# Moving the eight S5 half units to other iterations of the two loops over tiles

### Which function is being tuned?

```python
def hybrid_layer(x, c, r0, s0_re, s0_im, ...):
    h = rms_norm(x, norm1_g) * (1 + sc1) + sh1
    q, k, v, g, u, gate_r, gate_s = jnp.split(h @ w_in, ...)
    ret, r_new = retention(rotary(q), rotary(k), v, r0)          # chunks of 128 tokens
    ret = rms_normalize(ret) * silu(g)
    ssm, s_re, s_im = s5(u, s0_re, s0_im, ...)                   # diagonal complex scan
    ssm = gelu(ssm)
    ssm = ssm * sigmoid(ssm @ w_glu)
    merged = sigmoid(gate_r) * (ret @ w_br) + sigmoid(gate_s) * (ssm @ w_bs)
    x = x + gt1 * (merged @ w_out)
    h2 = rms_norm(x, norm2_g) * (1 + sc2) + sh2
    x = x + gt2 * (square(relu(h2 @ w_up)) @ w_down)
    return x, r_new, s_re, s_im
```

### What does the change do?

Half units were begun in iterations 5, 7, 9, 11, 13, 15, 17, 19 and ended in 7 to 21. They are now begun in 6, 8, 11, 13, 16, 18, 20, 22 and ended in 8, 10, 13, 15, 18, 20, 22, 24. Loop one has five starts and four ends in place of six and five. The loads of half units 2 to 7 move along, by 0 to 3 iterations; those of 0 and 1 stay in iteration 5. Seven of the eight w_up loads move from iteration 22 to 25. Waits that guard shared banks and buffers follow.

```diff
+        S_IT = [6, 8, 11, 13, 16, 18, 20, 22]
         def s_begun(it):
-            return (it - 5) // 2 if it % 2 == 1 and 5 <= it <= 19 else None
+            return S_IT.index(it) if it in S_IT else None
         def s_ended(it):
-            return (it - 7) // 2 if it % 2 == 1 and 7 <= it <= 21 else None
+            return s_begun(it - 2)
...
                     else:
                         e.wait_ge(r_rt, 2 * NT - 1 + hh)
+                        if s_begun(16) is not None:
+                            e.wait_ge(s_Dc, 2 * s_begun(16) + 1 + hh)
+                            e.wait_ge(s_a, 2 * s_begun(16) + 1 + hh)
...
-                if s == 3:
+                if s == 2:
                     e.wait_ge(e_y, 1)
...
-                    e.wait_ge(s_y, 6)
+                    e.wait_ge(s_y, 4)
                     e.tensor_copy(out=SpD, in_=SD).then_inc(e_Sp, 1)
...
-                if it == 22:
+                if it == 25:
                     e.wait_ge(s_gl, 16)
...
                     for k in range(1, 8):
                         load_wup(k)
...
-                for s, t in ((2, 8), (3, 10), (4, 13), (5, 14)):
+                for s, t in ((2, 9), (3, 11), (4, 14), (5, 16)):
                     if T == t:
                         load_U8(s)
...
                 if it == 17:
-                    load_U8(6)
                     load_ssm(1)
                     store_ret(15)
+                if it == 19:
+                    load_U8(6)
...
-                    load_U8(7)
...
                 if it == 21:
+                    load_U8(7)
+                if it == 22:
                     load_ssm(2)
...
-                if it == 22:
+                if it == 24:
                     e.wait_ge(s_f, 40)
                     e.dma_start(out=o_ssp, in_=SL.rearrange("p c g -> p (c g)")).then_inc(d_ssp, 16)
```

More of the change, by code:

```diff
@@ L850, in gate_s @@
                         e.wait_ge(r_gs, NT)
-                    if s_begun(16 + T) is not None:
+                    if T >= 1 and s_begun(16 + T) is not None:
                         e.wait_ge(s_Dc, 2 * s_begun(16 + T) + 1 + hh)
@@ L941, in pe_program @@
                     e.wait_ge(p_cr, 1)
-                    e.wait_ge(s_gl, 2 * s_ended(17) + 1)
+                    if s_ended(17) is not None:
+                        e.wait_ge(s_gl, 2 * s_ended(17) + 1)
                     retT_1(16, 4)
```

### What did one profiled run look like?

One profiled execution on the slowest core, in us unless ns is written; L12 is line 12 of the kernel. 1 busy time (PEld: TensorE's weight loads), 2 busy tenths in 40 slices (PEclk: granted clock), 3 DMA queues, 4 the chain that ended last, 5 costly groups with the idle time before them and its releaser, 6 DMA issues.

```text
span 1323.3 us, 32028 instructions; the slowest of 8 cores (1305.6 to 1323.3 us)
## 1 busy us (share of the span) xinstructions
PE 1086.9 (82%) x12388; PEld 795.5 (60%) x12388; DVE 515.3 (39%) x1020; ACT 387.1 (29%) x874; POOL 327.2 (25%) x415
## 2 busy tenths in 40 slices
PE   0138793688887869999899997399999999999994
PEld 0115461365554557788788876177776677776662
DVE  3823342565665634434344432023332223332222
ACT  1014452354454422334334333012221112221110
POOL 5854552632632351303111252000000000000000
PEclk9968896988787878889899999599999999999998
DMA  9991475894773296238943359611212111212101
GB/s 168 174 165 48 103 156 102 154 168 116 136 184 69 73 170 151 77 113 165 231 140 117 111 123 212 145 57 57 90 64 72 57 57 57 96 58 73 56 25 40
DMA packets 141651, 146.72 MB, mean 111 GB/s; under 512 B 64264, under 2 KB 103816, under 8 KB 141472
## 3 DMA queue, kind: packets, MB, share of 16 engines
q1 hardware_dynamic: 102000, 99.06, 24.7%
q0 software_dynamic: 39504, 45.63, 23.4%
HBM read 151.83 MB, written 38.43 MB: 144 GB/s over the span
## 4 chain that ended last, share of the span: by engine, by line
PE 61%; DMA 11%; POOL 9%; DVE 7%; issue 6%; ACT 2%; SPq 2%; another core or an unknown queue 1%; DVEq 0%; POOLq 0%; ACTq 0%
PE PS L1003 18%; PE PS L988 16%; PE PS L840 5%; POOL arena L502 4%; DMA arena<-w_in 4%; PE PS L879 3%; PE PS L857 3%; DMA arena<-w_down 3%; PE PS L588 2%; PE PS L568 2%; PE PS L907 2%; PE PS L749 1%; PE PS L750 1%; DMA arena<-w_bs 1%; POOL arena L1895 1%
## 5 line engine op out<-in xcount | busy, mean ns | idle before, releaser
L1003 PE MATMUL PS<-arena 128*128 128x512 bf16 x1088 | 243.8, 385 | 28.9 <-DMA arena<-w_down 28.9
L988 PEld LDWEIGHTS PS<-arena 128*128 128x128 bf16 x4352 | 244.4, 98 | 3.9 <-issue 0.4
L988 PE MATMUL PS<-arena 128*128 128x128 bf16 x4352 | 245.9, 219 | 0.3 <-issue 0.3
L1003 PEld LDWEIGHTS PS<-arena 128*128 128x128 bf16 x1088 | 106.9, 99 | 158.3 <-issue 37.6
L2004 POOL TENSOR_TENSOR arena<-arena 128x1 f32<-128x1 f32 x17 | 9.3, 550 | 505.9 <-DVE arena L1794 505.9
L1787 DVE TENSOR_TENSOR arena<-PS,arena 128x1024 f32<-128x1024 f32 x17 | 20.8, 1224 | 245.0 <-PE PS L1003 245.0
L1051 ACT ACTIVATE arena<-PS,arena 128x128 bf16<-128x128 bf16 x256 | 93.0, 478 | 62.3 <-PE PS L541 62.1
L1270 ACT ACTIVATE arena<-arena 128x1024 bf16<-128x1024 f32 x17 | 18.0, 1057 | 317.5 <-DVE arena L1790 317.5
L1262 ACT ACTIVATE arena<-PS 128x512 bf16<-128x512 f32 x136 | 77.4, 593 | 108.1 <-PE PS L988 67.2
L1762 DVE TENSOR_TENSOR arena<-arena 128x512 bf16<-128x512 bf16 x136 | 56.3, 424 | 95.9 <-ACT arena L1262 94.9
L568 PE MATMUL PS<-arena 128*128 128x512 bf16 x272 | 80.9, 465 | 14.6 <-DMA arena<-w_in 12.0
(11 more groups left out here) (187 smaller groups left out, 1563.0 us busy)
## 6 DMA issues: line engine op xcount, KB each, us to landing
arena<-xin SPq DMA_DIRECT2D x34, 512.0 KB, 4.5
arena<-w_ada POOLq DMA_DIRECT2D x96, 128.0 KB, 6.7
arena<-k_rot SPq DMA_DIRECT2D x17, 512.0 KB, 5.7
x1d<-arena SPq DMA_DIRECT2D x17, 512.0 KB, 3.4
arena<-x1d SPq DMA_DIRECT2D x17, 512.0 KB, 4.7
yout<-arena SPq DMA_DIRECT2D x17, 512.0 KB, 3.0
arena<-w_in POOLq DMA_DIRECT2D x32, 256.0 KB, 14.4
arena<-w_up POOLq DMA_DIRECT2D x8, 1024.0 KB, 32.5
```

What stands on the lines that cost most here:

```text
L988: ins = e.matmul(bank(2 + i % 4)[:, fi * 128:(fi + 1) * 128], lhsT=wup[k][:, f * 128:(f + 1) * 128], rhs=hT2[T % 2][:, k, :], start=k == 0 ...
L1003: ins = e.matmul(bank(6 + hf), lhsT=hid2[T % 2][:, f, :], rhs=wdn(f)[:, hf * 512:(hf + 1) * 512], start=i == 0, stop=i == 31)
```

### What were the times without the change?

| what | value |
|---|---|
| time, median of 3 runs | 1326.08 us (1324.4 to 1326.22) |
| profiled execution, its own time | 1324.96 us |
| its span, slowest core | 1323.3 us (the cores: 1305.6 to 1323.3 us) |
| PE busy | 1086.9 us, 82% |
| DVE, ACT, POOL busy | 515.3, 387.1, 327.2 us |

### What did the forecast say?

In loop one PE was taken as the busiest engine, stopping where data comes late. Gains of 7.8 + 11 less losses of 2 and 2 gave about 15 us less: 1311 us, range 1297 to 1325.

### Did it help?

The kernel now needs 1.6% more time.

| what | before | changed |
|---|---|---|
| time, median of 4 runs each | 1326.15 us | 1349.99 us |
| ratio changed to before | | 1.0162, 95% interval 1.0116 to 1.0209 |
| profiled execution, its own time | 1324.96 us | 1350.18 us |
| its span, slowest core | 1323.3 us | 1348.5 us (core 2) |
| spans of all cores | 1305.6 to 1323.3 us | 1324.9 to 1348.5 us |

The change costs 24 us where 15 us of gain were forecast.

The account below looks back on a forecast made before the run.

Parts of the forecast that it names:

- The wait for half unit 4's input, 7.8 us, goes whole: Loop one, iteration 13: PE's 7.8 us stop for half unit 4's reordered input vanishes, as transfers get two iterations, not none.
- Of the 20.6 us for half unit 0, 11 go: Loop one, iteration 5: starting half unit 0 one iteration later gains 11 of PE's 20.6 us stop; full DMA follows.
- One half unit moved to loop two costs about what it saves, a loss of 2 us: A half unit costs about the same in either loop; moving one from loop one to loop two loses 2 us.
- The price of 11.4 us for a pair of iterations: Loop two: a pair with one start and one end takes 43.1 us, one without 31.7, so a half unit costs 11.4.
- The w_up burst moves from 22 to 25 and holds up the small transfers there as it did before, 2 us more: Loop two: small transfers are held up in 25 as before; PE's 5.6 us wait for hTd moves and may grow by 2.
- The strongest way to slower, 1331 us: Main case against a gain, about 1331 us; slower by over 0.2% was given a chance of 0.13.
- three roads: Early stop only moves to the full DMA stretch; GpSimd reaches iteration 16's w_br loads later; w_up burst lowers undisturbed iterations' clock.

### Why was the prediction wrong?

The main cause of the measured loss is a collision that the change makes in passing. It moves seven w_up loads (a burst of 7 MB as stored, issued within 5.7 us by GpSimd) from iteration 22 to 25. In 26, SyncE issues eight small gathers that bring the last unit's S5 output back for a matrix product in 27. With the burst 9 us ahead of them the gathers take 42.94 us to issue in place of 5.33, PE waits 36.4 us, and iteration 27 lasts 52.4 in place of 15.8 us. Moving the burst alone, in the kernel before, gave the same wait (34.0 us) and 1360.79 us against 1331.8, 2.3% slower. The changed kernel with the burst in 28 had no such wait and took 1327.37 us, 0.4% faster than before; with the seven loads spread over 25 to 31 it took 1318.22 us, 0.9% faster.

The steps of the prediction, one by one:

- *The wait for half unit 4's input, 7.8 us, goes whole.* (A half unit is an eighth of the prompt's S5 branch.) Right: there is no such wait left.
- *Of the 20.6 us for half unit 0, 11 go.* Right in mechanism, the size roughly so: the page of the changed kernel has 13.1 us left, in another core than the page before. Over the eight cores a median of 20.6 us became 12.1, so 8.5 went, and in core 0 it was 10.6. The load comes no sooner: its last transfer on the chain landed at 224.6 us before and at 226.4 us in the changed kernel. PE does one more iteration in the meantime and then meets it. The full DMA stretch behind did not take the gain back: from 230 to 280 us PE did 41.89 us of work in place of 37.23.
- *One half unit moved to loop two costs about what it saves, a loss of 2 us.* Wrong in size. Loop one got 20.6 us shorter from 5 to 17, of which the two waits are 15.3 us by the two pages, so the half unit gave back about 5 us. In loop two, iterations 19 to 27 took 164.6 us in the changed kernel and 146.8 us in the kernel before with only its burst moved to 25: 17.8 us more. The net loss is about 12.5 us in place of 2. The price of 11.4 us for a pair of iterations was near: iterations 20 and 21 of the changed kernel took 44.1 us together, and so did 22 and 23, against 31.7 us for a pair without S5 work: 12.4 us. (The pair that the prediction read, 20 and 21 before, holds a scan and an end, not a start; the pair with a start before, 19 and 20, took 44.1 us.) The count was what failed: the last half unit ends in 24 in place of 21, so that three more iterations of loop two carry S5 work, not two, and three at 5.7 us more are 17 us. That loop one would give as much back was an assumption without a row; why it gave so little is not shown.
- *The w_up burst moves from 22 to 25 and holds up the small transfers there as it did before, 2 us more.* This is the step that failed: in place of 2 us, iteration 27 alone got 36.6 us longer. The burst's price by itself did stay about the same: without it in 22, iterations 22 to 27 took 7.7 us less, and in 28 it cost 8.9 us. But what waits behind it depends on the iteration. Before, the loads behind it were few packets: from 600 to 612 us only 16 of 671 packets were under 512 bytes, hTd's 256 KB landed 11.7 us after its issue, and PE waited 5.6 us for it. In 26 there is a load, likewise used one iteration later, that is made of 4,096 packets of 128 bytes, and it cannot be issued sooner, since its one buffer is read until 26 by the last w_glu product of the unit before. The prediction listed hTd, from its row, and did not ask what else SyncE issues in 25 to 27.
- *The strongest way to slower, 1331 us.* It named three roads, and none was the one. The early stop did not only move, as said. GpSimd did not come later to the w_br loads: it issued them 6.4 us after the start of iteration 17 before and 2.2 us ahead of it in the changed kernel (core 0 and core 2). And the burst did not lower the clock of iterations that ran undisturbed. The granted clock did fall, to a mean of 0.58 from 660 to 700 us, near the lower of its two levels (1.2 of 2.4 GHz), but with PE busy for 3.63 of those 40 us: it fell during the wait and did not cause it. In 28 to 33 the iterations took 77.6 us, as before.

Why a half-megabyte load can wait 36 us: while w_up packets were pending, the two queues moved 2300 and 2299 packets in the 30 us from 661 us on, one for one. A gather's packet of 128 bytes had a turn after each w_up packet of 2048 bytes, which took one engine about 0.21 us (1.002 x 30 us x 16 engines / 2300). Eight gathers of 64 KB are 4,096 such packets, 256 on each of 16 engines; by this estimate 256 x 0.21 is 54 us had the burst lasted to their end. In fact their packets moved from 660 to 698 us: the burst ran out from 692 us on, and the rest went fast. The first 10 us, from their issue at 650.56 us on, went to transfers that SyncE had issued before them, which took turns with the burst as well. With w_up cut into 512-byte packets the counts were again equal, 4205 and 4197 in 20 us, and the gathers took 15.75 us. The Trainium skill's page "DMA: Bandwidth & Descriptors", in its section on queues, rings and completion order, says that each DMA engine goes round its queues at the granularity of packets, where a packet typically holds several descriptors. The counts of these traces agree with it, in both packet sizes; whether a packet as the profile counts it is one of these is not shown.

With the collision taken away, what remains of the change is small: 0.4% faster with the burst in 28, where a burst costs about what it cost before, against the 1.1% forecast.

### What carries over to other kernels?

When a change moves a bulk load, list every transfer of the other queues that is issued while it drains, and for each one its packet size and how long until it is used; a small-packet gather with one iteration to spare was the costliest thing here to put behind megabytes. Price the move of a transfer by what stands at its new place, not by what stood at the old one. A bulk load that isn't urgent is better issued in pieces, one an iteration: here that took the changed kernel from 1.6% slower than before to 0.9% faster; but cutting its packets small is not the way here, since the engine that issued them then stood 9 to 49 us before further loads.

### What did the runs show of the hardware?

- Two DMA queues with work pending moved equal numbers of packets: 2300 and 2299 with packets of 2048 bytes against 128, 4205 and 4197 with 512 against mostly 128. In the first case the queue with small packets got 0.32 MB while the other moved 4.55 MB.
- SyncE itself is held: it took up to 13.88 us over one gather's issue instruction, and what stood behind the eight in its program came after them (the store of x1 at 693.61 us). A queue's earlier transfers go first: no gather's packet moved until 660 us, 10 us after the first was issued.
- GpSimd issued seven loads of 512 packets each within 5.7 us. Of loads of 2048 packets it issued six in 7.08 us and stood 49.46 us before the seventh; of loads of 8192 packets of 128 bytes it stood 9 to 20 us before each one after the first. In those two runs PE paid 47.2 and 75.5 us for it.
